# Four reorderings in a hybrid encoder layer: the state-space recurrence, residual rows, the norm's turns, and whole evictions in the attention heads

### What is the reference?

```python
h = h + 0.5 * swiglu(rmsnorm(h, g1), wg1, wu1, wd1)          # first feed-forward, D_FF = 2816
n = rmsnorm(h, mix_norm); z = n @ w_in                        # c_q | c_kv | k_rope | u | gate_attn | gate_ssm
attn = MLA(c_q, c_kv, k_rope)                                 # 8 heads, 64 + 32 dims of a key, softmax over 1,024 keys
y = S5_forward(u) + S5_backward(u) + D * u                    # 32 groups of 16 channels, 64 complex states each
glu = gelu(y) @ w_glu + b_glu
ssm = glu[:, :512] * sigmoid(glu[:, 512:])
merged = sigmoid(gate_attn) * (attn @ w_o_attn) + sigmoid(gate_ssm) * (ssm @ w_o_ssm)
h = h + merged @ w_out
h = h + 0.5 * swiglu(rmsnorm(h, g2), wg2, wu2, wd2)           # second feed-forward
out = rmsnorm(h, final_norm)
```

### What does the change do?

The recurrence begins as soon as the chunk states are there; the eight within-chunk additions are put behind recurrence steps 10 to 13 and 28 to 31, with gate product 1 between the fourth and fifth within-chunk product. The decay factors are loaded sooner. The two forward copies stand behind gate 11 and not gate 8. In the projection's seam the fifth turn is done ahead of the first weight unit, and the later turns one per unit. In the heads `PARTS` is 1: each turned group is evicted by one copy and one subtraction of 1,024 columns, and the next group's transposes wait for the whole of it. In the merge the residual rows are loaded in eight tiles.

```diff
--- before.py
+++ after.py
@@ -296,12 +296,9 @@
         act.activation(self.stat[:, 2, rest], self.stat[:, 1, rest], ACT.Sqrt).then_inc(self.s_sqrt, 1)
         for i in range(1, self.AHEAD):
             self.act_high(act, i)
-        for n in range(2):
-            rp.high(act, n)
         for i in range(self.AHEAD, ST):
+            rp.high(act, i - self.AHEAD)
             self.act_high(act, i)
-            if i < ST - 2:
-                rp.high(act, i - 2)
 
     def dve_rows(self, dve, i):
         n, m = i - self.AHEAD, self.TILES[i]
@@ -336,14 +333,11 @@
         self.dve_rows(dve, 4)
         for i in range(1, self.AHEAD):
             self.dve_low(dve, i)
-        rp.low(dve, 0)
-        self.dve_rows(dve, 5)
-        rp.low(dve, 1)
         for i in range(self.AHEAD, ST):
+            rp.low(dve, i - self.AHEAD)
+            if i + 1 < ST:
+                self.dve_rows(dve, i + 1)
             self.dve_low(dve, i)
-            if i < ST - 2:
-                self.dve_rows(dve, i + 2)
-                rp.low(dve, i - 2)
 
     def act_high(self, act, i):
         act.wait_ge(self.s_tr, i + 1)
@@ -1576,14 +1570,14 @@
         @block.tensor
         def _(pe):
             ahead, rest = norm.TILES[:norm.AHEAD], norm.TILES[norm.AHEAD:]
-            for i in range(norm.AHEAD):
+            for i in range(norm.AHEAD + 1):
                 norm.pe(pe, i)
             for n in range(rp.S):
                 if n == 0:
                     pe.wait_ge(norm.s_lo, norm.AHEAD)
                 rp.tiles(pe, n, ahead, rest[-1])
-                for i in ((4,), (5,), (6, 7), ())[n]:
-                    norm.pe(pe, i)
+                if norm.AHEAD + 1 + n < ST:
+                    norm.pe(pe, norm.AHEAD + 1 + n)
             pe.wait_ge(norm.s_lo, ST)
             for n in range(rp.S):
                 rp.tiles(pe, n, rest, rest[-1])
@@ -1635,6 +1629,7 @@
 GATES_FIRST = 13
 BLOCKS = 4
 GATES_AFTER = (13, 14, None, 15)
+WITHIN_AFTER = (10, 11, 12, 13, 28, 29, 30, 31)
 
 
 def ssm_phase(nc, w, rows, rows_at, ident, psum, nT_hi, nT_lo, u, gates, kern_dram, C_dram, lam8_dram):
@@ -1665,12 +1660,12 @@
         @block.sync
         def _(sp):
             side.gp.load(sp, 0)
+            sp.dma_start(lam8[:].rearrange("p a b g -> p (a b g)"), lam8_dram).then_inc(s["lam"], 16)
             sp.dma_start(Db, w["ssm_d"][0:1, :].rearrange("a (g i) -> a g i", i=SG).broadcast_to([P, GROUPS, SG])).then_inc(s["d"], 16)
             for t in range(T):
                 at = (T - 1 - t) * SG
                 sp.dma_start(M[t * SG:(t + 1) * SG], kern_dram[:, :, at:at + P]).then_inc(s["m"], 16)
             side.gp.load(sp, 1)
-            sp.dma_start(lam8[:].rearrange("p a b g -> p (a b g)"), lam8_dram).then_inc(s["lam"], 16)
             side.gp.load(sp, 2)
             side.gp.load(sp, 3)
             sp.wait_ge(s["within"], NQ)
@@ -1701,6 +1696,8 @@
             side.gp.product(pe, 0)
             pe.wait_ge(s["m"], 16 * T)
             for q in range(NQ):
+                if q == NQ // 2:
+                    side.gp.product(pe, 1)
                 if q < 4:
                     pe.wait_ge(s["ec"], 2 * (2 * NQ - 3 + q))
                 else:
@@ -1708,9 +1705,9 @@
                 for g in range(4 * q, 4 * q + 4):
                     mm = pe.matmul(psum[:, 4 + q % 4, g % 4 * P:(g % 4 + 1) * P], UT[:, g, :], M[:, g, :], start=True, stop=True)
                 mm.then_inc(s["within"], 1)
+            for n in range(2, GATES_FIRST):
+                side.gp.product(pe, n)
             pe.wait_ge(s["wadd"], NQ)
-            for n in range(1, GATES_FIRST):
-                side.gp.product(pe, n)
             pe.wait_ge(s["ec"], 4 * NQ)
             pe.wait_ge(s["c"], 16)
             for b in range(BLOCKS):
@@ -1757,7 +1754,7 @@
                                ACT.Gelu_apprx_tanh).then_inc(s["gelu"], 1)
             for n in range(GATES_FIRST - 1):
                 side.sigmoid(act, n)
-                if n == GATES_FIRST - 5:
+                if n == GATES_FIRST - 2:
                     forward(0)
                     forward(1)
             side.sigmoid(act, GATES_FIRST - 1)
@@ -1786,7 +1783,7 @@
                 dve.wait_ge(s["ut"], q + 1)
                 dve.tensor_copy(UT[:, 4 * q:4 * q + 4, :], psum[:, 4 + q % 4, :].rearrange("p (g c) -> p g c", g=4)).then_inc(s["utc"], 1)
             dve.memset(H[:, 0], 0.0).then_inc(s["scan"], 1)
-            for q in range(NQ):
+            def within(q):
                 g = slice(4 * q, 4 * q + 4)
                 dve.wait_ge(s["ud"], q + 1)
                 dve.wait_ge(s["within"], q + 1)
@@ -1802,6 +1799,8 @@
                 dve.tensor_tensor(H[:, n + 1], H[:, n + 1], prod[:, 0], ALU.add).then_inc(s["sum"], 1)
                 dve.wait_ge(s["sum"], n + 1)
                 dve.tensor_tensor(H[:, n + 1], H[:, n + 1], prod[:, 1, ::-1], ALU.add).then_inc(s["scan"], 1)
+                if n in WITHIN_AFTER:
+                    within(WITHIN_AFTER.index(n))
             dve.wait_ge(s["scan"], CH)
 
             def backward(b):
@@ -1834,7 +1833,7 @@
     with Phase(nc) as ctx:
         sem = semaphores(nc, ctx, "mx")
         KB = 1024
-        KD, HALF_R, LAG, SLOTS_P, PARTS = NOPE + ROPE, ROPE // 2, 2, 3, 2
+        KD, HALF_R, LAG, SLOTS_P, PARTS = NOPE + ROPE, ROPE // 2, 2, 3, 1
         PROJECT_AT, QUERIES_AT = (0, 1, 4, 5), (2, 3)
         C, S, Rp = slice(64, 96), slice(96, 128), slice(64, 128)
         ctx.enter_context(nc.sbuf_tensor("mx_space", [P, ((MIXER_KB - 16) * KB + 64) // 4], F32))
@@ -2425,7 +2424,7 @@
         s_store = [sem(f"store{i}") for i in range(QUAD)]
         norm = Rstd(stat, sem("var"), sem("sqrt"), sem("link"))
         s_g, s_p = [sem("g0"), sem("g1")], [sem("p0"), sem("p1")]
-        s_sum, s_hi, s_lo, s_kept = sem("sum"), sem("hi"), sem("lo"), sem("kept")
+        s_sum, s_hi, s_lo, s_kept = sem("sum"), sem("hi"), sem("lo"), [sem("kept0"), sem("kept1")]
         NU = 2 * KT
         two = lambda ap: ap.rearrange("p (a b) -> p a b", a=2)
         block = ctx.enter_context(nc.Block())
@@ -2452,6 +2451,9 @@
             else:
                 dve.wait_ge(s_unit, (share + 1) * KT)
             dve.tensor_tensor(two(rows[:, m, :]), psum[:, bank(i, 0):bank(i, 0) + 2, :], two(rows[:, m, :]), ALU.add).then_inc(s_add, 1)
+
+        def take(sp, m):
+            sp.dma_start(rows[:, m, :], kept[m * P:(m + 1) * P, :]).then_inc(s_kept[m // QUAD], 16)
 
         def bank(i, half):
             return 2 * ((i + 2) % QUAD) + half
@@ -2464,13 +2466,15 @@
                 sp.dma_start(gate[:, n % 2, :], gates[n * P:(n + 1) * P, :]).then_inc(s_g[n % 2], 16)
                 sp.dma_start(part[:, n % 2, :], partial[n * P:(n + 1) * P, :]).then_inc(s_p[n % 2], 16)
                 woa.load(sp, n + AHEAD)
-                if n == 1:
-                    sp.dma_start(rows[:], kept.rearrange("(m p) d -> p m d", p=P)).then_inc(s_kept, 16)
+                if n >= QUAD:
+                    take(sp, n - QUAD)
                 if n == 3:
                     load(sp, 0)
                     load(sp, 1)
             for u in range(2, NU):
                 load(sp, u)
+                if KT - 1 <= u < KT + 3:
+                    take(sp, u - KT + 1 + QUAD)
                 if u == 2:
                     sp.wait_ge(woa.mm_done, KT)
                     sp.dma_start(gb[:], gain.rearrange("(a d) -> a d", a=1).broadcast_to([P, D])).then_inc(s_gain, 16)
@@ -2549,7 +2553,7 @@
             for u in range(2, NU):
                 low(dve, u)
                 if u == KT:
-                    dve.wait_ge(s_kept, 16)
+                    dve.wait_ge(s_kept[0], 16 * QUAD)
                     for i in range(QUAD):
                         add(dve, 0, i)
                 if u in (KT + 5, KT + 6):
@@ -2564,6 +2568,7 @@
                     i = u - KT - 4
                     dve.wait_ge(s_sq, 2 * i + 2)
                     norm.var(dve, i, slice(2 * i, 2 * i + 2))
+            dve.wait_ge(s_kept[1], 16 * QUAD)
             for i in range(QUAD):
                 add(dve, 1, i)
```

### What did one profiled run look like?

How to read it: one execution, slowest core, us unless ns; L and a number is a source line. 1 busy time by engine, 2 the same in 40 slices (tenths; PEclk the granted TensorE clock), 3 DMA queues, 4 the chain that set the end, 5 groups by cost and what they waited for, 6 DMA issues and landing times. The chain is left out here.

```text
span 2279.3 us, 27668 instructions
## 1 busy us (share of the span) xinstructions
PE 2150.0 (94%) x10074; PEld 1778.2 (78%) x10074; DVE 1468.7 (64%) x2300; ACT 918.1 (40%) x1551; POOL 611.4 (27%) x510
## 2 busy tenths in 40 slices
PE   5899999999998999959899999889899999999997
PEld 4778888887887998848777887778678888887886
DVE  7787667657777426951457887554766565657777
ACT  5423333324445342124426778422532323224444
POOL 5336877740000021201002333100533333310000
PEclk9999999999998999979999999999999999999999
DMA  3423334349333455311430000273123232349333
GB/s 120 107 89 122 118 117 139 122 171 339 97 112 114 135 86 163 97 42 55 131 130 25 7 6 15 93 257 126 56 88 120 88 121 88 120 148 342 101 97 111
DMA packets 234471, 263.00 MB, mean 115 GB/s; under 512 B 34720, under 2 KB 169376, under 8 KB 233824
## 3 DMA queue, kind: packets, MB, share of 16 engines
q1 hardware_dynamic: 234336, 261.23, 36.1%
HBM read 184.60 MB, written 76.58 MB: 115 GB/s over the span
## 5 line engine op out<-in xcount | busy, mean ns | idle before, releaser
L48 PE MATMUL psum<-f_B_hi,f_A_hi 128*128 128x512 f32 x1232 | 488.4, 396 | 24.7 <-DVE f_A_lo L1053 12.9
L50 PE MATMUL psum<-f_B_hi,f_A_lo 128*128 128x512 f32 x1232 | 483.3, 392 | 0.0
L49 PE MATMUL psum<-f_B_lo,f_A_hi 128*128 128x512 f32 x1232 | 483.0, 392 | 0.0
L48 PEld LDWEIGHTS psum<-f_B_hi,f_A_hi 128*128 128x128 f32 x1232 | 233.5, 190 | 76.5 <-DVE f_A_lo L1053 20.1
L50 PEld LDWEIGHTS psum<-f_B_hi,f_A_lo 128*128 128x128 f32 x1232 | 233.3, 189 | 49.4
L49 PEld LDWEIGHTS psum<-f_B_lo,f_A_hi 128*128 128x128 f32 x1232 | 233.6, 190 | 47.6
L939 ACT CAST f_A_hi<-f_S 128x512 fp32r<-128x512 f32 x176 | 109.3, 622 | 348.4 <-PE psum L50 340.3
L48 PE MATMUL psum<-f_wd,f_hh 128*128 128x512 f32 x616 | 240.4, 390 | 3.6 <-DVE f_wd L1099 3.6
L50 PE MATMUL psum<-f_wd,f_hh 128*128 128x512 f32 x616 | 240.4, 390 | 0.0
L49 PE MATMUL psum<-f_wd,f_hh 128*128 128x512 f32 x616 | 240.3, 390 | 0.0
L1328 POOL TENSOR_TENSOR f_S<-f_raw 128x512 f32<-128x512 f32 x86 | 129.9, 1511 | 304.4 <-DVE f_A_lo L1053 284.2
(11 more groups left out here) (335 smaller groups left out, 4191.7 us busy)
## 6 DMA issues: line engine op xcount, KB each, us to landing
f_h_raw<-hidden SPq DMA_DIRECT2D x154, 256.0 KB, 2.6
hidden<-rows SPq DMA_DIRECT2D x44, 768.0 KB, 4.7
f_raw<-ffn_w_gate SPq DMA_DIRECT2D x44, 512.0 KB, 5.2
f_raw<-ffn_w_up SPq DMA_DIRECT2D x44, 512.0 KB, 5.0
f_wd_raw<-ffn_w_down SPq DMA_DIRECT2D x44, 512.0 KB, 8.9
rows<-x SPq DMA_DIRECT2D x16, 512.0 KB, 7.4
ga_raw<-w_in SPq DMA_DIRECT2D x16, 512.0 KB, 4.6
gates<-ga_sig SPq DMA_DIRECT2D x32, 256.0 KB, 2.3
```

What stands on the lines that cost most here:

```text
L48: pe.matmul(out, lhs_hi, rhs_hi, start=first, stop=False, skip_group_check=go_on)
L49: pe.matmul(out, lhs_hi, rhs_lo, start=False, stop=False, skip_group_check=go_on)
L50: return pe.matmul(out, lhs_lo, rhs_hi, start=False, stop=last, skip_group_check=go_on)
```

### How long did it take before?

| | before |
|---|---|
| median of 3 runs | 2278.45 us |
| profiled execution's own time | 2281.39 us |
| its span | 2279.3 us |
| TensorE busy (PE) | 2150.0 us, 94% |
| VectorE busy (DVE) | 1468.7 us, 64% |
| ScalarE busy (ACT) | 918.1 us, 40% |
| GpSimd busy (POOL) | 611.4 us, 27% |
| first and last start of the heads' turned copies (line 2126) | 1210.6 us, 1451.5 us |
| 1208 to 1455 us (heads): TensorE, VectorE, ScalarE busy of 247 us | 238.6, 194.8, 192.7 us |
| 870 to 1010 us (recurrence): TensorE busy of 140 us, granted clock | 115.8 us, 0.93 |

### Faster or slower?

Slower: a run takes 0.76% more time than it did.

The changed kernel takes 2295.49 us (median of 4 runs, 2293.22 to 2296.83) against 2277.84 us before (median of 4 runs, 2277.05 to 2278.88). The ratio is 1.0076, with a 95% interval from 1.0059 to 1.0094: about 17.7 us slower. The profiled execution's own time was 2296.83 us, its span 2295.0 us.

What follows compares the result with a forecast made beforehand. The prediction took the heads' ScalarE and VectorE loop, 4.6 us a group against TensorE's 3.8, as the limit there; 2278.5 + 60 (heads) - 25 (state space) - 6 (merge) - 3 (norm) = 2304.5 us, predicted 2304, range 2287 to 2323.

Steps and rivals of the forecast that it cites:

- The heads' term: Attention heads: whole evictions make the ScalarE and VectorE loop 4.6 us a group, beyond TensorE's work; 60 us longer in all.
- the head's odd jobs: Attention heads: small side work that stops fitting beside the longer loop; about 6 us longer.
- The state-space term: State-space phase: sooner recurrence and later forward copies end TensorE's 23.4 us wait, with the early gate product 25 us back.
- the early second gate product: State-space phase: gate product 1, moved between the within-chunk products, brings about 2 us more back.
- The merge's term: Merge: residual rows loaded by tiles relieve the 7.7 us wait for the product with the gates; 6 us back.
- The norm's turn: Turns at the norm: TensorE's 5.5 us wait for low weights gives 3 us back.
- The alternative: Attention heads: TensorE's order already sets most gaps, so only 20 us are lost; 2265 us in all, chance of faster 0.09.

### Why was the prediction right in its direction, and where its terms were off?

**The main cause.** The kernel became slower because the whole eviction made a loop of ScalarE and VectorE the limit of the attention heads. Both engines work in the order in which their instructions stand: VectorE took the maximum of a group behind the subtraction of an older one, ScalarE took its exponential behind that maximum, and copied the next turned group behind that exponential. With 1,024 columns in one copy and one subtraction, one turn of the loop takes 4.53 us in the trace (1.11 exponential, 1.04 copy, 1.14 subtraction, 1.24 maximum, from start to start), and the heads took 288.8 us from the first of the 64 copies to the last. VectorE stood 101.1 us for copies, with the maximum behind the subtraction in its order, though no maximum had to wait for its scores. In this the trace agrees with the Trainium skill, PSUM — Partial Sum Buffer, section "Engine vs sequencer instructions", which says that ScalarE's and VectorE's queues are strictly first in, first out. By halves the second half of the subtraction stands behind the maximum and outside the loop, and the stage took 240.9 us. With whole evictions as the only change to the kernel before, it took 2329.42 us and not 2279.54, 49.9 us more. With halves restored in the changed kernel it took 2248.33 us.

**It is the order, and less the size of the eviction.** With evictions kept whole, but the maximum ahead of the subtraction and the scores ahead of the turn, the stage fell from 288.8 to 254.8 us. That is 34.0 of the 47.9 us, and the kernel took 2262.88 us. With halves in the same new order the stage took 245.6 us: 9.2 us are the price of the whole eviction itself, which fits the waits of TensorE's transposes for a free pair of PSUM banks, 8.6 us shorter by halves, and 4.7 us are the price of the new order. The maximum and the scores were moved together, and no run moves one alone; that the maximum's place did it rests on the trace, where no maximum waited for scores before the move.

**The heads' term, forecast 60 us longer, measured 47.9.** The mechanism was right and the sizes were too large. The forecast had turns of 4.6 us, 54 us more over the stage, and 6 us for the head's odd jobs (scaling, spreading, queries). The turn was 4.53 us, as the whole copy reached its subtraction after 1.04 us and not 1.11. The forecast multiplied by 64 (64 turns of 4.60 us are 294.4 us; it wrote 295) and compared with 241 us, which spans 63 turns: 63 x 4.53 = 285.4 us is 44.5 us more than 240.9. What is left of the 47.9 us for the odd jobs is 3.4 us and not 6; it lies in eight turns of 4.79 to 5.10 us. That they cost so little fits the idle time of both engines inside the loop, 84.6 us of ScalarE's waiting for maxima and 101.1 us of VectorE's waiting for copies; no run shows it apart.

**The state-space term, forecast 25 us back, measured 16.2.** The step that failed is that the early second gate product would bring 2 us more. The 23.4 us wait of TensorE behind the recurrence did go, and ScalarE's forward copies of the recurrence's result started at 1007.07 us without idle time before them. The forecast gave this to two causes, the sooner start and the later place of the copies. The recurrence began 18.1 us sooner (855.7 and not 873.8 us) and ended 8.0 us sooner (990.1 and not 998.1), as the within-chunk additions stand inside it now; since it ended ahead of 1007.07 us even before the change, the later place alone would have been enough by these times, and no run tells the two apart. But the early product delayed the last within-chunk products, the 4 MB load that waits for them went out at 881.60 us and not 873.11, and the gate stores queued behind it. Gate product 3 then waited 9.0 us, and from 890 to 910 us the granted clock was 0.74. With that product alone put back behind the within-chunk products, the changed kernel took 2290.50 us and not 2295.49, and the output products began 6.0 us sooner: the stage then took 176.1 us, 22.3 less than the 198.4 before, where the forecast without its 2 us was 23. So the early product cost 6 us and brought none.

**The merge's term, forecast 6 us back, measured 10.9.** The wait of 7.7 us for the product with the gates went, as forecast, with the residual rows in eight loads in place of one of 4 MB. VectorE had stood 9.37 us for the gate tile that this product needs, and afterwards 1.75 us at most behind the first tile. From the first gated value to the first product with `w_out` the merge took 34.4 to 34.6 us in all five kernels with eight loads and 45.3 and 44.1 us in the two with one, whole evictions or halves in the heads; no run changes the loads alone. The size was off, since the wait's price was more than itself: this is TensorE's timeline of the kernel before, just ahead of the wait and behind it:

```profile
1482.49 0.39 PE L49 MATMUL psum<-aT_lo,woa_hi 128*128 128x512 f32 x1
1482.72 0.39 PE L50 MATMUL psum<-aT_hi,woa_lo 128*128 128x512 f32 x1
1490.84 0.77 PE L48 MATMUL psum<-aT_hi,woa_hi 128*128 128x512 f32 x1 [7.73 <-DVE mg_val L2539]
1491.40 0.63 PE L49 MATMUL psum<-aT_lo,woa_hi 128*128 128x512 f32 x1
1491.83 0.63 PE L50 MATMUL psum<-aT_hi,woa_lo 128*128 128x512 f32 x1
1492.26 0.63 PE L48 MATMUL psum<-aT_hi,woa_hi 128*128 128x512 f32 x1
```

The products behind the wait start 0.43 us apart, those ahead of it 0.23 us. That is the lower of TensorE's two levels, 1.2 GHz: the granted clock was 1.00 over 1475 to 1483 us and 0.50 over 1490 to 1495 us. From 1490.84 to 1496.91 us fourteen products took 6.07 us and not 3.2. After the change the corresponding 35 us of gated products run at a granted clock of 1.00 without a wait. The forecast did not price the slow restart.

**The norm's turn, forecast 3 us back, measured 2.7.** The wait for low weights fell from 5.5 to 1.7 us, and a new wait of 2.0 us at the turns came in. The chunk states began at 834.0 us and not 836.7; in all the kernels with the new turns they began at 832.7 to 835.6 us, in the two with the old ones at 836.7 and 837.5.

**The sum.** The forecast was 2304 us with a range of 2287 to 2323; the time was 2295.49 us. That it came within 9 us owes something to luck, as its errors partly cancelled. In the profiled spans the change is 15.7 us, where 26 were forecast: the loss in the heads was 12 us less, the gain in the state space 9 us less, the gain in the merge 5 us more, and the stages taken as unchanged gave 2.5 us more, most of it behind the merge: from the first product with `w_out` to the last store it took 757.1 to 757.4 us with eight loads of the residual rows and 758.6 and 759.8 with one. The alternative, that the heads would lose only 20 us because TensorE's order sets the gaps, fell: 47.9 us were lost, and TensorE was busy 214.8 us and not 238.6 of the 247 us from 1208 to 1455.

### What carries over to other kernels?

Before merging two small instructions into one, look at what stands between them in the engine's order. If it releases the other engine, the second half was outside the loop of the two engines, and merging puts it inside: add up one turn of the loop from start to start and compare it with the pace of the bounding engine. When work is moved ahead on one engine, follow what waits for the work it displaces, here a 4 MB load and the stores in the queue behind it.

### What did the runs show of the hardware?

- A whole copy from PSUM took 1003 ns and two halves 2 x 586 ns; a whole subtraction took 1225 ns and two halves 2 x 686 ns. So merging saved time of each instruction (VectorE's subtractions of the turned groups took 78.4 us and not 87.8), and with whole evictions as the only change the kernel lost 49.9 us. The Trainium skill, Perfetto Trace Analysis, section "Optimizing Scalar/DVE Operations", says that grouping operations can help where the engine is saturated; here neither was (163.7 and 159.2 us busy of 247 us), and the trace agrees with that condition.
- The maximum started 0.61 us behind the start of a half subtraction that is recorded with 0.69 us, and 1.14 us behind a whole one recorded with 1.22 us: recorded durations of neighbours on one engine overlap, so along a chain the start-to-start times are to be added, not the durations.
- Without TensorE's wait of 7.7 us the merge was 10.9 us shorter; 2.9 of the other 3.2 us lie in the fourteen products behind the wait, most of which ran at half the clock.
